# The last chunk's decode convolution split between GpSimd and VectorE

**Trace summary.** One profiled execution on the slowest core, in us unless ns is written; L12 is line 12 of the kernel. 1 busy time (PEld: TensorE's weight loads), 2 busy tenths in 40 slices (PEclk: granted clock), 3 DMA queues, 4 the chain that ended last, 5 costly groups with the idle time before them and its releaser, 6 DMA issues.

```text
span 1500.5 us, 28447 instructions
## 1 busy us (share of the span) xinstructions
PE 1460.8 (97%) x11276; PEld 1349.6 (90%) x11276; DVE 979.5 (65%) x1475; ACT 909.1 (61%) x1658; POOL 269.2 (18%) x469
## 2 busy tenths in 40 slices
PE   5999999999999999999999989999999999999998
PEld 4777659999999999999889856679999999999997
DVE  4799966878744878645546356664887754767643
ACT  4699877777643776535435556654767643666633
POOL 2488810000000332100000022210000000322200
PEclk9999999999999999999999999999999999999999
DMA  9887683345554454653337366653255554454653
GB/s 381 304 292 281 250 282 127 95 161 170 187 176 141 157 165 161 196 172 127 127 105 260 113 225 225 226 198 117 84 171 169 172 181 153 144 168 167 196 166 101
DMA packets 72117, 273.50 MB, mean 182 GB/s; under 512 B 8064, under 2 KB 10128, under 8 KB 71600
## 3 DMA queue, kind: packets, MB, share of 16 engines
q1 hardware_dynamic: 65824, 247.69, 48.7%
q0 software_dynamic: 5872, 23.64, 4.6%
q10 hardware_dynamic: 288, 0.35, 0.1%
HBM read 262.80 MB, written 8.85 MB: 181 GB/s over the span
## 4 chain that ended last, share of the span: by engine, by line
PE 83%; DVE 10%; ACT 4%; issue 2%; DMA 0%; POOL 0%; DVEq 0%; SPq 0%; ACTq 0%
PE ps L736 65%; DVE ps L1879 4%; PE ps L987 3%; PE ps L713 3%; PE ps L1059 1%; PE ps L1065 1%; PE ps L1042 1%; PE ps L1126 1%; PE ps L1078 1%; PE ps L1093 1%; PE ps L792 1%; DVE w_lo L1710 1%; DVE y L1996 1%; PE ps L902 1%; ACT w_att L1614 1%
## 5 line engine op out<-in xcount | busy, mean ns | idle before, releaser
L736 PE MATMUL ps<-h_hi,w_hi 128*128 128x288 f32 x1920 | 570.9, 297 | 3.8 <-DVE w_lo L1710 2.1
L736 PE MATMUL ps<-h_lo,w_hi 128*128 128x288 f32 x1920 | 565.3, 294 | 0.0
L736 PE MATMUL ps<-h_hi,w_lo 128*128 128x288 f32 x1920 | 565.3, 294 | 0.0
L1710 DVE TENSOR_TENSOR w_lo<-raw,w_hi 128x1024 fp32r<-128x1024 f32 (+1 forms) x296 | 387.3, 1310 | 228.5 <-ACT w_hi L1270 228.2
L1270 ACT ACTIVATE w_hi<-raw 128x1024 fp32r<-128x1024 f32 (+1 forms) x309 | 347.0, 1124 | 106.4 <-PE ps L736 73.1
L736 PEld LDWEIGHTS ps<-h_hi,w_hi 128*128 128x128 f32 x1920 | 360.1, 188 | 10.4 <-DVE h_lo L1784 4.3
L736 PEld LDWEIGHTS ps<-h_lo,w_hi 128*128 128x128 f32 x1920 | 360.1, 188 | 1.1 <-issue 0.2
L736 PEld LDWEIGHTS ps<-h_hi,w_lo 128*128 128x128 f32 x1920 | 360.0, 188 | 0.0
L736 PE MATMUL ps<-act_hi,w_hi 128*128 128x288 f32 x704 | 208.4, 296 | 0.0
L736 PE MATMUL ps<-act_lo,w_hi 128*128 128x288 f32 x704 | 207.7, 295 | 0.0
L736 PE MATMUL ps<-act_hi,w_lo 128*128 128x288 f32 x704 | 207.0, 294 | 0.0
(11 more groups left out here) (265 smaller groups left out, 2075.8 us busy)
## 6 DMA issues: line engine op xcount, KB each, us to landing
raw<-w_k_dram SPq DMA_DIRECT2D x245, 512.0 KB, 3.5
raw<-w_down_dram SPq DMA_DIRECT2D x64, 704.0 KB, 4.1
ada_w<-w_ada_dram SPq DMA_DIRECT2D x71, 512.0 KB, 6.3
k_page<-cache_kt_dram SPq DMA_DIRECT2D x32, 512.0 KB, 5.2
v_page<-cache_v_dram POOLq DMA_DIRECT2D x32, 512.0 KB, 5.1
ada_h<-w_ada_dram SPq DMA_DIRECT2D x7, 512.0 KB, 6.2
ada_u<-w_ada_dram SPq DMA_DIRECT2D x6, 512.0 KB, 15.0
ada_g<-w_ada_dram SPq DMA_DIRECT2D x6, 512.0 KB, 6.0
```

The lines of the kernel that those rows point to most:

```text
L736: mm = pe.matmul(ps[:, BANK[b], 0:HALF], lhsT=w[s][:, kb * P:(kb + 1) * P], rhs=v[:, at, :] if down else v[:, at, lo:hi], start=(at == 0 a ...
L1710: dve.tensor_tensor(w_lo[s][:, 0:cols], raw[n % RING][:, 0:cols], w_hi[s][:, 0:cols].bitcast(F32), ALU.subtract).then_inc(s_lo, 1)
```

**Old kernel.**

| | us |
|---|---|
| median of 3 runs | 1504.09 |
| the profiled execution, its time / its span | 1502.1 / 1500.5 |
| TensorE (PE) busy | 1460.8 (97%) |
| VectorE (DVE) busy | 979.5 (65%) |
| ScalarE (ACT) busy | 909.1 (61%) |
| GpSimd (POOL) busy | 269.2 (18%) |

**Task.**

```python
def causal_depthwise_conv(x, buf, w, b):        # width 31, 1024 channels
    xp = jnp.concatenate([buf.astype(x.dtype), x], axis=1)
    y = lax.conv_general_dilated(xp, w[:, None, :], (1,), 'VALID', feature_group_count=ch, ...)
    return y + b, xp[:, -(width - 1):, :]

def conformer_conv(h, buf, w_in, w_dw, b_dw, ln_g, ln_b, w_out):
    a, gate = jnp.split(h @ w_in, 2, axis=-1)
    u = a * jax.nn.sigmoid(gate)
    u, tail = causal_depthwise_conv(u, buf, w_dw, b_dw)
    u = layernorm(u, ln_g, ln_b)
    return jax.nn.silu(u) @ w_out, tail
```

**Patch.** For the last chunk (number 7) GpSimd computes the taps over k = 0 to 29 as 30 products into `s_prod`, right behind the first norm, and folds them with five adds into `y`. At that time the columns of `u_s` for the new rows of chunk 7 are read too, as they arrive in `u_s` with the stored state (the host pads the state with zeros there). After `glu(7)` VectorE adds the new rows' taps, eight dependent multiply-adds, in `new_taps`. ScalarE waits with its first product into `s_prod` until GpSimd is through, and makes no products for chunk 7. On VectorE the reduction of chunk 6 moves from before the taps of chunk 7 to behind the centring of half 0; TensorE's half-1 sum of chunk 6 moves behind the squares of half 0.

```diff
+STATE_STEPS = WA - 1 + 5
@@ TensorE
             for n in range(C - 1):
                 mean_sum(n, 0)
-                mean_sum(n, 1)
+                if n < C - 2:
+                    mean_sum(n, 1)
             mean_sum(C - 1, 0)
             late_pieces(ADA_RING)
             for p in range(C // 2):
                 square_sum(0, p)
+            mean_sum(C - 2, 1)
             mean_sum(C - 1, 1)
@@ ScalarE
                     if i:
                         act.wait_ge(conv_seq, i)
+                    else:
+                        act.wait_ge(state_tap, STATE_STEPS)
...
-            tap_products(C - 1, range(0, 4))
-            for n in range(4, POOL_TAPS[C - 1]):
-                seq_products(C - 1, range(4 * (n - 4), 4 * (n - 3)))
-                tap_products(C - 1, range(n, n + 1))
-            seq_products(C - 1, range(4 * (POOL_TAPS[C - 1] - 4), WA))
+            tap_products(C - 1, range(0, POOL_TAPS[C - 1]))
@@ VectorE
+            def new_taps(i):
+                old = seq(y[:, i, TP:TT])
+                dve.wait_ge(state_tap, STATE_STEPS)
+                for n, k in enumerate(range(WA - 1, WA - 1 - TS, -1)):
+                    first = WA - 1 - k
+                    if n:
+                        dve.wait_ge(new_tap, n)
+                    ins = dve.scalar_tensor_tensor(out=old[:, :, first:TS], in0=u_s[:, i, :, WA - 1:WA - 1 + TS - first],
+                                                   scalar=prm("w_a_dw", i * WA + k), in1=old[:, :, first:TS],
+                                                   op0=ALU.mult, op1=ALU.add)
+                    ins.then_inc(conv_seq if n == TS - 1 else new_tap, 1)
...
                 late_taps(i - 1, range(early, made))
-                seq_conv(i - 1)
+                if i < C - 1:
+                    seq_conv(i - 1)
...
             for p in range(C // 2):
                 centre(0, p)
-            seq_conv(C - 1)
+            seq_conv(C - 2)
+            new_taps(C - 1)
@@ GpSimd
             pool.memset(u_p[:, :, 0:WA - 1], 0.0).then_inc(pads_ready, 1)
+            pool.wait_ge(s_state, 16)
+            pool.wait_ge(h_ready, C)
+            for k in range(WA - 1):
+                src, w = u_s[:, C - 1, :, k:k + TS], prm("w_a_dw", (C - 1) * WA + k)
+                if k == 0:
+                    ins = pool.tensor_scalar(s_prod[:, :, :, k], src, w, prm("b_a_dw", C - 1), ALU.mult, ALU.add)
+                else:
+                    ins = pool.tensor_scalar(s_prod[:, :, :, k], src, w, None, ALU.mult)
+                ins.then_inc(state_tap, 1)
+            for n, (width, other) in enumerate(((15, 15), (7, 8), (4, 4), (2, 2), (1, 1))):
+                pool.wait_ge(state_tap, WA - 1 + n)
+                out = s_prod[:, :, :, 0:width] if width > 1 else seq(y[:, C - 1, TP:TT]).unsqueeze(3)
+                pool.tensor_tensor(out, s_prod[:, :, :, 0:width], s_prod[:, :, :, other:other + width], ALU.add)
+                    .then_inc(state_tap, 1)
```

More of the change, by code:

```diff
@@ L552, in trunk_kernel @@
             sem(n) for n in ("hn_made", "hn_seq_step", "silu_made", "h_hi_ready", "h_ready"))
+        state_tap, new_tap = sem("last_state_taps"), sem("last_new_taps")
         taps, conv_seq, conv_centred, pads_ready = (
@@ L2300, in _ @@
             pool.memset(u_p[:, :, 0:WA - 1], 0.0).then_inc(pads_ready, 1)
+            pool.wait_ge(s_state, 16)
[10 more added lines that the diff above has]
+                out = s_prod[:, :, :, 0:width] if width > 1 else seq(y[:, C - 1, TP:TT]).unsqueeze(3)
+                pool.tensor_tensor(out, s_prod[:, :, :, 0:width], s_prod[:, :, :, other:other + width], ALU.add)                    .then_inc(state_tap, 1)
             def split_ahead(b):
```

**Forecast.** VectorE was taken to set the pace between 80 and 203 us, then TensorE; from 1504.09 us, some 0.8 us won behind the last chunk less 0.2 us at the front gave 1503.5 us, with 1501.4 to 1505.2 holding 8 times in 10.

**Effect.** New time over old: 1.0023, so close to no change.

The changed kernel takes 1507.18 us (median of 22 runs, 1504.92 to 1508.96) against 1503.62 us (22 runs) of the kernel before: a ratio of 1.0023, 95% interval 1.0017 to 1.0028. It is slower by about 3.5 us, where 0.6 us faster was forecast (1503.5 us, from the 1504.09 us then known). The profiled execution took 1507.43 us (span 1505.8 us).

The account below looks back on a forecast made before the run.

Parts of the forecast that it names:

- some 0.8 us won behind the last chunk: VectorE's 0.74 us wait before centring half 1 goes, plus or minus eight adds against 2.21 us: 0.4 to 1.3 us.
- 0.2 us lost at the front: GpSimd ends near 59 us, about where ScalarE begins products at 59.79 us; 0.2 us taken off for delay.
- the 9 us put down: GpSimd's idle 13.96 us before 58.75 us: 30 products at an estimated 0.3 us each, 9 us in all.
- the 4.7 us put down: GpSimd's five adds at the front: 1856 elements, at 1.29 us for 512, some 4.7 us.
- the strongest on the other side: GpSimd product at 0.55 us: ends near 66 us, slip 6 to 7 us, about 1509 us; slower by over 0.2%: 0.09.
- A delay of a microsecond or two there would mostly be absorbed: Front, where ScalarE begins its first products at 59.79 us: GpSimd ending a microsecond or two late would cost little.
- what is lost before 203 us is carried to the end: After 203 us TensorE sets the pace, so earlier gains or losses reach the end nearly unchanged.
- The price of the eight multiply-adds: VectorE behind the last chunk: eight dependent multiply-adds replace a 2.21 us reduction, put at 1.7 to 2.6 us.
- the 0.74 us that VectorE waited before it centred half 1: VectorE's wait for the half-1 mean goes, as TensorE has its squares behind it by then: 0.74 us won.
- taps, mean and centring of half 0 should come about 2.2 us earlier: Last chunk: chunk 6's reduction, 2.21 us, leaves the path before the taps, so half 0 comes about 2.2 us earlier.

**Why the prediction was wrong.**

The forecast was 1503.5 us, 0.6 us below the 1504.09 us then known: some 0.8 us won behind the last chunk, 0.2 us lost at the front. Measured were 1507.18 us against 1503.62 us, slower by 0.23%.

**The main cause** is the time that GpSimd needs for the 30 products. The prediction put one at 0.3 us, from a copy of 64 elements at 253 ns plus something for the scalar, and so let GpSimd end near 59 us, just when ScalarE starts its own products. The trace shows 29 of them in 13.90 us, 0.48 us each on the mean, and all of GpSimd's work ending at 65.0 us. The mean has two parts. Timelines of VectorE and GpSimd in the changed kernel:

```profile
49.49 2.54 DVE L1712 TENSOR_TENSOR w_lo<-raw,w_hi 128x1024 fp32r<-128x1024 f32 x2
...
49.79 2.62 POOL L2325 TENSOR_SCALAR s_prod<-u_s,par 128x64 f32<-128x64 f32 x2
...
52.31 7.18 POOL L2325 TENSOR_SCALAR s_prod<-u_s,par 128x64 f32<-128x64 f32 x17
```

The last 17 products, with no weight split of VectorE (`w_lo` from `raw` and `w_hi`) beside them, took 7.18 us, 0.42 us each. The two that lie beside VectorE's two weight splits took 2.62 us, 1.3 us each. So of the 5 us by which the 30 products overran the 9 us put down, some 3.5 us are the plain price, 0.42 instead of 0.3 us, and some 1.7 us are lost in those two. That the splits are what held them up is read from the overlap alone; no run moved the splits.

The adds, as instruction groups of GpSimd in the changed kernel, 44 to 66 us (busy us, mean ns of one):

```profile
L2330 POOL TENSOR_TENSOR s_prod<-s_prod 128x960 f32<-128x960 f32 x1 | 2.3, 2288 | 0.1
...
L2330 POOL TENSOR_TENSOR y<-s_prod 128x64 f32<-128x64 f32 x1 | 0.3, 337 | 0.1
```

The five adds took 5.4 us with their waits, against the 4.7 us put down. That sizing was sound: the longest and the shortest add give (2288 - 337) / (960 - 64) = 2.18 ns per element. The Trainium skill, GPSIMD Engine Reference, "Elementwise — side-by-side cycle accounting", has 4497 ns for an add of 2048 elements, 2.2 ns each; this trace agrees. It was the price of the product that failed, a kind of instruction that the trace before has no row for.

**From there to the end** the way was the one that the prediction named as the strongest on the other side, with 0.55 us per product, a slip of 6 to 7 us and about 1509 us. ScalarE waits 4.71 us, VectorE's first reduction 4.55 us; 1.47 us of it replace a wait for TensorE that VectorE had anyway; the other 3.05 us reach the last chunk, since VectorE has no further idle time in the chunks between. "A delay of a microsecond or two there would mostly be absorbed" fits this 1.47 us, but the delay was three times that. That what is lost before 203 us is carried to the end was right: from the first step of the normed half 0 to the end of the span it is 1298.3 to 1298.6 us in all five profiles.

**That this is the cause** was shown from both sides. With GpSimd's work and ScalarE's wait put into the kernel before, and nothing else of the change, the kernel took 1506.87 us against 1503.17 us: the whole loss. With the change complete but 29 of the products made by 8 instructions of 232 elements (0.61 us each from start to start, GpSimd through at 57.9 us), it took 1502.89 us against 1503.17 us: no loss left. With GpSimd's products in a buffer of their own, so that ScalarE doesn't wait for GpSimd's last fold, it took 1504.22 us, which by the times alone is not clear of the kernel before (ratio 1.0005, interval 0.9996 to 1.0014). In its trace ScalarE waits 3.34 us for GpSimd at the ring of prompt products instead, and the normed half 0 is 1.72 us late. GpSimd being late is the cause, and the shared buffer only the first of the two waits by which it shows.

**The gain behind the last chunk** was forecast as 0.4 to 1.3 us and is 0.07 us. With 29 of the products made by the 8 larger instructions, it is 34.19 us from the `u` of the last chunk to the first step of the normed half 0, against 34.26 us before; that step came 0.36 us late, and the `u` of the last chunk had already been 0.43 us late. The price of the eight multiply-adds was right (2.29 us, forecast 1.7 to 2.6), and the 0.74 us that VectorE waited before it centred half 1 did vanish. What failed is "taps, mean and centring of half 0 should come about 2.2 us earlier". From the `u` of the last chunk on, the taps did end 1.9 us earlier (1.49 + 0.43), but the centring came only 1.45 us earlier (1.02 + 0.43): TensorE's own row of work, matmul taps, 28 matmuls of 3.63 us, then the sums of 7.06 us, had ended 0.64 us ahead of VectorE's last taps before (192.51 against 193.15 us), and now ended 1.28 us behind them (193.60 against 192.32 us). The 0.8 us that are missing from the 2.2 us are what was to be won.

**The profile of the changed kernel shows 4.68 us** at the normed half 0, more than the 3.5 us of the medians. 1.7 us of it lie in a dip of TensorE's granted clock (0.62 for 4 us) behind 3.47 us of idle time, which stretched 20 matmuls from 8.85 to 10.55 us. With the front put alone into the kernel before TensorE was idle 3.33 us at the same place, the clock stayed at 1.00, and the normed half 0 was 3.10 us late; the loss by the medians was 3.7 us. In how many of the runs the dip comes, and so what share of the 3.5 us it has, is left open.

**What to carry to other kernels.**

An engine's idle gap isn't free room when others wait at its end: 14 us of idle GpSimd were given 20 us of work, ScalarE waited for GpSimd, and VectorE, which sets the pace, for ScalarE. Where a small instruction that no row prices is to run thirty times, every 0.1 us of error in its price is 3 us of forecast; here turning the loop round, from one instruction per tap to one per output row, took the products from 14 us to 5 us with the same values. And where work is taken from the engine that ends last, look how far ahead of it the next one ends: here it was 0.64 us.

**What the runs showed of the hardware that was not expected.**

A product of 64 elements by a scalar held per partition cost GpSimd 0.42 us from start to start, and 1.3 us beside a weight split of VectorE; a two-input product of 232 elements cost 0.61 us. And the larger form wasn't free for VectorE. Instruction groups of VectorE, 48 to 64 us, in the kernel with the 8 products of 232 elements:

```profile
L1712 DVE TENSOR_TENSOR w_lo<-raw,w_hi 128x1024 fp32r<-128x1024 f32 x2 | 5.3, 2710 | 0.0
```

and of GpSimd, 44 to 66 us, in the same kernel:

```profile
L2330 POOL TENSOR_TENSOR s_prod<-s_prod 128x960 f32<-128x960 f32 x1 | 3.2, 3177 | 0.1
```

The same two weight splits took 1216 ns each in the kernel before, with GpSimd idle, and 1306 ns on the mean beside GpSimd's small one-input products, where the products were the ones to lengthen; beside its two-input instructions they took 2710 ns on the mean, and GpSimd's widest add 3177 ns instead of 2288 ns. Here it cost little, as VectorE had waited 3.8 us for TensorE at that point, and still waited 1.13 us. The Trainium skill, GPSIMD Engine Reference, "Key points", says that GpSimd shares its SBUF interfaces with VectorE and contends with VectorE instructions of two SBUF inputs; the split is such an instruction, and the trace agrees, with a factor of 2.2.
